# Token-major matmuls with 512-column weight slabs in paired ring slots

## The diff under test

A new `load_slab2` fills two neighbouring ring slots with one slab of 512 columns and returns both slots' trackers; it skips one slot if the next is odd. The output and down projections use it with 512-column matmuls and one 512-column addition per group. In the own pass V and G of a head become the two halves of one slab, filled by two DMAs: one 512-column group per tile, then the copy of V and the SiLU of G, with ticks after the 4th, 8th and 12th matmul and one at the end. The prefix pass keeps 256 columns for V. Apart from that, the first two slab loads of the kernel now also wait for the loads into the three input-tile buffers.

```diff
--- before.py
+++ after.py
@@ -218,6 +218,7 @@
         ring_modes[n_] = ([Hv(i * sz_, sz_ // 2) for i in range(n_)], [Buf() for _ in range(n_)],
                           [T.new_dsem("ring%d_%d" % (n_, i)) for i in range(n_)])
     cur_mode = [4]
+    first_slabs = [2]
     slab_ctr = [0]
 
     def switch_mode(n_new):
@@ -288,9 +289,26 @@
         slab_ctr[0] += 1
         ncols = sum(p[1] for p in pieces)
         view = ring_v[i][:, 0:kt * ncols].rearrange("p (k n) -> p k n", k=kt)
+        extra = []
+        if first_slabs[0] > 0:
+            first_slabs[0] -= 1
+            extra = P0B[0:3]
         for (src, n, c0) in pieces:
-            T.dma("pool", view[:, :, c0:c0 + n], src.rearrange("(k p) n -> p k n", p=128), ring_s[i], writes=[ring_b[i]])
+            T.dma("pool", view[:, :, c0:c0 + n], src.rearrange("(k p) n -> p k n", p=128), ring_s[i], reads=extra, writes=[ring_b[i]])
         return view, ring_b[i]
+
+    def load_slab2(pieces, kt):
+        assert cur_mode[0] == 4
+        ring_v, ring_b, ring_s = ring_modes[4]
+        if slab_ctr[0] % 2 == 1:
+            slab_ctr[0] += 1
+        i = slab_ctr[0] % 4
+        slab_ctr[0] += 2
+        ncols = sum(p[1] for p in pieces)
+        view = Hv(RING[i], 8192)[:, 0:kt * ncols].rearrange("p (k n) -> p k n", k=kt)
+        for (src, n, c0) in pieces:
+            T.dma("pool", view[:, :, c0:c0 + n], src.rearrange("(k p) n -> p k n", p=128), ring_s[i], writes=[ring_b[i], ring_b[i + 1]])
+        return view, [ring_b[i], ring_b[i + 1]]
 
     def mm(out, lhsT, rhs, start, stop, reads, bank, inc):
         T.op("pe", lambda e, out=out, lhsT=lhsT, rhs=rhs, start=start, stop=stop: e.matmul(out, lhsT=lhsT, rhs=rhs, start=start, stop=stop),
@@ -693,11 +711,22 @@
                     if h == 3:
                         e_stage(0)
                     vcol, gcol = VB + h * 256, GB + h * 256
-                slab, sb = load_slab([(w_in[:, vcol: vcol + 256], 256, 0)], KT)
-                proj_tm(slab, sb, tiles, lambda p, bk, ti, n: act(VS[hb][0:n, ti, :], p, AF.Copy, reads=[PB[bk]], writes=[B_VS[hb]]))
-                if not prefix:
-                    slab, sb = load_slab([(w_in[:, gcol: gcol + 256], 256, 0)], KT)
-                    proj_tm(slab, sb, tiles, silu_evac(lambda ti, n: S2[hb][0:n, ti, :], B_S2[hb]))
+                if prefix:
+                    slab, sb = load_slab([(w_in[:, vcol: vcol + 256], 256, 0)], KT)
+                    proj_tm(slab, sb, tiles, lambda p, bk, ti, n: act(VS[hb][0:n, ti, :], p, AF.Copy, reads=[PB[bk]], writes=[B_VS[hb]]))
+                else:
+                    slab, sbl = load_slab2([(w_in[:, vcol: vcol + 256], 256, 0), (w_in[:, gcol: gcol + 256], 256, 256)], KT)
+                    sev = silu_evac(lambda ti, n: S2[hb][0:n, ti, :], B_S2[hb])
+                    for ti, (t0, t1) in enumerate(tiles):
+                        n = t1 - t0
+                        bk = gb()
+                        for kt in range(KT):
+                            mm(ps[bk][0:n, 0:512], HT[:, kt, t0:t1], slab[:, kt, 0:512], kt == 0, kt == KT - 1, [B_HT] + sbl, bk, kt == KT - 1)
+                            if kt in (3, 7, 11) and n > 16:
+                                tick()
+                        act(VS[hb][0:n, ti, :], ps[bk][0:n, 0:256], AF.Copy, reads=[PB[bk]], writes=[B_VS[hb]])
+                        sev(ps[bk][0:n, 256:512], bk, ti, n)
+                        tick()
                 drain()
                 pending.append(attention(br, h, hb, prefix, elast, ebuf))
                 if not prefix:
@@ -751,23 +780,23 @@
     B_X1 = [Buf() for _ in range(9)]
     for ti, (t0, t1) in enumerate(OWN_TILES):
         T.dma("sp", X1[ti][0:t1 - t0, :], xo[t0:t1, :], x1_s[ti], writes=[B_X1[ti]])
-    def wout_group(slab, sb, cg, ti):
+    def wout_group(slab, sbl, cg, ti):
         t0, t1 = OWN_TILES[ti]
         n = t1 - t0
         bk = gb()
         for kt in range(KT):
-            mm(ps[bk][0:n, 0:256], MT[:, kt, t0:t1], slab[:, kt, :], kt == 0, kt == KT - 1, [B_MT, sb], bk, kt == KT - 1)
-        xs_ = X1[ti][0:n, cg * 256:(cg + 1) * 256]
-        tt(xs_, xs_, ps[bk][0:n, 0:256], ALU.add, [PB[bk], B_X1[ti]], [B_X1[ti]])
-
-    for cg in range(4):
-        slab, sb = load_slab([(w_out[:, cg * 256:(cg + 1) * 256], 256, 0)], KT)
+            mm(ps[bk][0:n, 0:512], MT[:, kt, t0:t1], slab[:, kt, :], kt == 0, kt == KT - 1, [B_MT] + sbl, bk, kt == KT - 1)
+        xs_ = X1[ti][0:n, cg * 512:(cg + 1) * 512]
+        tt(xs_, xs_, ps[bk][0:n, 0:512], ALU.add, [PB[bk], B_X1[ti]], [B_X1[ti]])
+
+    for cg in range(2):
+        slab, sbl = load_slab2([(w_out[:, cg * 512:(cg + 1) * 512], 512, 0)], KT)
         for ti in range(9):
-            wout_group(slab, sb, cg, ti)
-    slabs2 = [load_slab([(w_out[:, cg * 256:(cg + 1) * 256], 256, 0)], KT) for cg in range(4, 8)]
+            wout_group(slab, sbl, cg, ti)
+    slabs2 = [load_slab2([(w_out[:, cg * 512:(cg + 1) * 512], 512, 0)], KT) for cg in range(2, 4)]
     norm2_tile = norm_transpose(None, OWN_TILES, C_NFFN, from_x1=[(X1[i], B_X1[i]) for i in range(9)], only_setup=True)
     for ti in range(9):
-        for j, cg in enumerate(range(4, 8)):
+        for j, cg in enumerate(range(2, 4)):
             wout_group(slabs2[j][0], slabs2[j][1], cg, ti)
         if ti >= 1:
             norm2_tile(ti - 1)
@@ -799,22 +828,22 @@
                     sigmoid_to(FT[i], B_FT[i], ps[ba][:, 0:n], ba, n)
                     tt(FT[2 + i][:, 0:n], ps[ba][:, 0:n], FT[i][:, 0:n], ALU.mult, [PB[ba], B_FT[i]], [B_FT[2 + i]])
                     tt(ACTT[:, jt, t0:t1], FT[2 + i][:, 0:n], ps[bb][:, 0:n], ALU.mult, [B_FT[2 + i], PB[bb]], [B_ACTT])
-        def down_group(slab, sb, cg, ti):
+        def down_group(slab, sbl, cg, ti):
             t0, t1 = OWN_TILES[ti]
             n = t1 - t0
             bk = gb()
             for kt in range(11):
-                mm(ps[bk][0:n, 0:256], ACTT[:, kt, t0:t1], slab[:, kt, :], kt == 0, kt == 10, [B_ACTT, sb], bk, kt == 10)
-            xs_ = X1[ti][0:n, cg * 256:(cg + 1) * 256]
-            tt(xs_, xs_, ps[bk][0:n, 0:256], ALU.add, [PB[bk], B_X1[ti]], [B_X1[ti]])
-
-        for cg in range(8 if blk < 3 else 4):
-            slab, sb = load_slab([(w_fd[r0:r0 + 1408, cg * 256:(cg + 1) * 256], 256, 0)], 11)
+                mm(ps[bk][0:n, 0:512], ACTT[:, kt, t0:t1], slab[:, kt, :], kt == 0, kt == 10, [B_ACTT] + sbl, bk, kt == 10)
+            xs_ = X1[ti][0:n, cg * 512:(cg + 1) * 512]
+            tt(xs_, xs_, ps[bk][0:n, 0:512], ALU.add, [PB[bk], B_X1[ti]], [B_X1[ti]])
+
+        for cg in range(4 if blk < 3 else 2):
+            slab, sbl = load_slab2([(w_fd[r0:r0 + 1408, cg * 512:(cg + 1) * 512], 512, 0)], 11)
             for ti in range(9):
-                down_group(slab, sb, cg, ti)
+                down_group(slab, sbl, cg, ti)
 
     r0 = 3 * 1408
-    slabs3 = [load_slab([(w_fd[r0:r0 + 1408, cg * 256:(cg + 1) * 256], 256, 0)], 11) for cg in range(4, 8)]
+    slabs3 = [load_slab2([(w_fd[r0:r0 + 1408, cg * 512:(cg + 1) * 512], 512, 0)], 11) for cg in range(2, 4)]
     NFB = Fv(O_LATE, D); B_NFB = Buf()
     T.dma("sp", NFB, nfb, misc3_s, reads=B_FT, writes=[B_NFB] + B_FT)
     JN = Hv(O_LATE + 8192, D)
```

## What the kernel has to compute

```python
h = rmsnorm(x, norm_mix)
proj = h @ w_in                      # 2048 -> 11280
qa, ka, va, gdown, ga, qb, kb, vb, gb, mg = jnp.split(proj, offs, axis=-1)
...
o_a, sa = chunked_linear_attention(q, k, v, glog, s_gla, True)      # 4 heads, 128 x 256
o_a = rmsnorm(o_a) * silu(ga);  y_a = o_a @ w_gla_up
...
o_b, sb = chunked_linear_attention(qr, kr, vr, gr, s_ret, False)    # 4 heads, 256 x 256
o_b = head_layernorm(o_b) * silu(gb);  y_b = o_b @ w_ret_up
m = sigmoid(gate_a) * y_a + sigmoid(gate_b) * y_b
x = x + m @ w_out
x = x + (silu(h2 @ w_gate) * (h2 @ w_up)) @ w_down                  # h2 = rmsnorm(x), 2048 -> 5632 -> 2048
return rmsnorm(x, norm_final), sa, sb
```

## The kernel as it stood

| | |
|---|---|
| median of 3 runs | 2804.31 us (2803.58 to 2894.15) |
| the profiled execution's own time | 2803.63 us |
| its span | 2801.8 us, slowest of 8 cores (2771.7 to 2801.8) |
| PE matmul, weight loads | 86%, 54% of the span busy |
| VectorE, ScalarE, GpSimd | 34%, 32%, 8% |
| chain that ended last | PE 73%, DVE 9%, ACT 7%, issue 5%, DMA 4% |
| queue of the weight DMAs | 371,968 packets, 149.06 MB, 46.7% of 16 engines |

### Profiler output for the unedited kernel

How to read it: one execution, slowest core, us unless ns; L and a number is a source line. 1 busy time by engine, 2 the same in 40 slices (tenths; PEclk the granted TensorE clock), 3 DMA queues, 4 the chain that set the end, 5 groups by cost and what they waited for, 6 DMA issues and landing times.

```text
span 2801.8 us, 49243 instructions; the slowest of 8 cores (2771.7 to 2801.8 us)
## 1 busy us (share of the span) xinstructions
PE 2417.4 (86%) x17632; PEld 1504.8 (54%) x17632; DVE 957.9 (34%) x2080; ACT 890.1 (32%) x2130; POOL 225.9 (8%) x211
## 2 busy tenths in 40 slices
PE   4987668777687778749999987899999999999998
PEld 2655435545355445524444576545844774485466
DVE  4442453554634333332222224322322222232225
ACT  3233413435355444533433302232022102202213
POOL 0010000000000000001111100101000100000000
PEclk9998779888898899959999999999999999999999
DMA  8785546554656453456878591555645556465654
GB/s 191 108 124 57 105 79 110 133 122 106 136 102 136 76 86 69 78 97 62 74 69 75 82 171 15 79 73 58 83 64 61 73 71 76 55 82 68 76 78 143
DMA packets 442863, 252.54 MB, mean 90 GB/s; under 512 B 164288, under 2 KB 432080, under 8 KB 438352
## 3 DMA queue, kind: packets, MB, share of 16 engines
q0 software_dynamic: 371968, 149.06, 46.7%
q1 hardware_dynamic: 43008, 75.15, 8.8%
q10 hardware_dynamic: 27648, 25.18, 2.6%
HBM read 363.13 MB, written 35.26 MB: 142 GB/s over the span
## 4 chain that ended last, share of the span: by engine, by line
PE 73%; DVE 9%; ACT 7%; issue 5%; DMA 4%; DVEq 0%; ACTq 0%; SPq 0%; POOLq 0%
PE ps L296 73%; ACT arena L307 7%; DVE arena L310 4%; DVE arena L317 2%; DVE arena L313 2%; DMA arena<-xo 1%; DVE arena L618 1%; DMA arena<-cso 1%; DMA rs<-arena 1%; DVEq L132 0%; DMA arena<-sr 0%; DMA arena<-xp 0%; DMA arena<-w_out 0%; ACTq L132 0%; DMA arena<-w_fd 0%
## 5 line engine op out<-in xcount | busy, mean ns | idle before, releaser
L296 PE MATMUL ps<-arena 128*128 128x256 bf16 (+8 forms) x17632 | 2417.4, 295 | 375.2 <-DVE arena L317 126.3
L296 PEld LDWEIGHTS ps<-arena 128*128 128x128 bf16 (+3 forms) x17632 | 1504.8, 100 | 1287.5 <-issue 518.8
L307 ACT ACTIVATE arena<-arena 128x512 f32<-128x512 f32 (+11 forms) x1181 | 560.0, 477 | 632.7 <-DVE arena L310 243.5
L310 DVE TENSOR_TENSOR arena<-ps,arena 128x512 f32<-128x512 f32 (+7 forms) x700 | 346.8, 504 | 1027.7 <-ACT arena L307 608.2
L307 ACT ACTIVATE arena<-ps 128x256 bf16<-128x256 f32 (+6 forms) x721 | 287.1, 413 | 1231.9 <-PE ps L296 1224.6
L310 DVE TENSOR_TENSOR arena<-arena,ps 128x256 f32<-128x256 f32 (+3 forms) x492 | 218.5, 445 | 391.9 <-PE ps L296 351.5
L112 POOL DMA_DIRECT2D arena<-w_in x86 | 98.4, 1145 | 1235.7 <-PE ps L296 1180.0
L313 DVE SCALAR_TENSOR_TENSOR arena<-arena 128x256 f32<-128x256 f32 (+3 forms) x173 | 113.6, 656 | 168.6 <-ACT arena L307 168.1
L317 DVE TENSOR_SCALAR arena<-arena 16x256 bf16<-16x256 bf16 (+6 forms) x243 | 88.1, 368 | 61.8 <-ACT arena L307 60.9
L310 DVE TENSOR_TENSOR arena<-arena 128x16 bf16<-128x16 f32 (+2 forms) x160 | 93.3, 585 | 31.4 <-DMA arena<-cso 20.5
L313 DVE SCALAR_TENSOR_TENSOR arena<-arena,ps 128x256 f32<-128x256 f32 x192 | 83.1, 433 | 49.5 <-PE ps L296 31.7
(11 more groups left out here) (8 smaller groups left out, 6.4 us busy)
## 6 DMA issues: line engine op xcount, KB each, us to landing
arena<-w_in POOLq DMA_DIRECT2D x36, 1024.0 KB, 11.8
arena<-w_in POOLq DMA_DIRECT2D x48, 512.0 KB, 7.7
arena<-w_fd POOLq DMA_DIRECT2D x32, 704.0 KB, 8.9
arena<-w_fg POOLq DMA_DIRECT2D x20, 1024.0 KB, 9.5
arena<-w_fu POOLq DMA_DIRECT2D x20, 1024.0 KB, 14.3
arena<-xo SPq DMA_DIRECT2D x16, 1024.0 KB, 11.7
arena<-sr SPq DMA_DIRECT2D x128, 128.0 KB, 3.4
rs<-arena ACTq DMA_DIRECT2D x128, 128.0 KB, 3.3
```

What stands on the lines that cost most here:

```text
L296: T.op("pe", lambda e, out=out, lhsT=lhsT, rhs=rhs, start=start, stop=stop: e.matmul(out, lhsT=lhsT, rhs=rhs, start=start, stop=stop), rea ...
L307: T.op("act", lambda e, out=out, in_=in_, func=func, kw=kw: e.activation(out=out, in_=in_, func=func, **kw), reads=reads, writes=writes)
L310: T.op("dve", lambda e, out=out, in0=in0, in1=in1, op=op: e.tensor_tensor(out=out, in0=in0, in1=in1, op=op), reads=reads, writes=writes)
```

## Measured

Run time went up by 2.6%.

| | before | changed |
|---|---|---|
| median | 2805.12 us | 2878.32 us |
| ratio to before | 1 | 1.0258 (95% interval 1.0245 to 1.027) |
| span of the profiled run, slowest core | 2801.8 us | 2877.4 us |
| start to own pass, median of 8 cores | 354.5 us | 355.7 us |
| own pass (first cso load to last gp store) | 882.4 us | 950.1 us |

The account below looks back on a forecast made before the run. TensorE was taken to bound the output and down projections; -25 (fused pairs) - 20 (ScalarE eased) + 18 (tails) + 4 (first down slabs) + 8 (GLA slabs) = -15 us gave 2789 us, between 2748 and 2830 us.

Parts of the forecast that it names:

- Spreading the SiLU over a tile twice as long should ease ScalarE, 20 us less: Own pass, V and G: three SiLU passes per G tile spread over longer tiles, about 20 us less beyond the matmul saving.
- The ceiling of this term: Own pass: a V and G pair saves up to 74 ns, 85 us in all, if running like query and key matmuls.
- 25 us less from 3312 fused pairs at 7.4 ns: Output and down projections (2160 pairs) and own pass (1152): 7.4 ns saved per fused pair, about 25 us less.
- 18 us more in the two tails: Last w_out and w_fd slabs, hidden by one tile: waits about 16 and 12 us instead of 4.9 and 4.7.
- The 4 us forecast for the first down slab of each block: Down projection: the first slab of each block may add 1 us, four times.
- 8 us more in the GLA heads from later slabs: Own pass, GLA heads: V and G slab loads only behind the last head's, about 2 us more, four times.
- nothing from the delayed first slabs: Kernel start: delaying the first slab loads was counted as costing nothing.
- The strongest way to slower: Own pass: loads of two 11.8 us pieces not hidden, 10 us in each of eight heads, 2865 us; slower by over 2%: 0.05.

## Afterwards

### Why the prediction was wrong

The forecast was 15 us faster, 2789 us; the kernel became 2.6% slower, 2878.32 against 2805.12 us.

**The main cause is where the SiLU of G stands.** With V and G of a tile in one 512-column group, every tile ends with the V copy and the SiLU's exp, ln, exp on ScalarE and its multiply on VectorE in one piece, in the in-order programs of both engines, ahead of the attention or sample step of the head before. TensorE then waits at that step's small matmuls: in the slowest core of each kernel its idle time before the one-column matmuls of the sample steps rose from 89.7 to 121.0 us, before the 128-column ones, most of them the attention's, from 69.8 to 80.8 us. With only these four steps moved, one pass behind each inner tick of the next tile and everything else as changed, the own pass fell from 950.1 to 863.4 us (882.4 us before the change) and the kernel took 2789.4 and 2792.24 us. With the SiLU left out it took 837.7 us changed and 826.6 us before, so the SiLU costs 112 us in one order and 56 us in the other. Which of the two engines' queues carries more of it was not separated, nor whether it is the splitting of the SiLU or its distance from the tile's end that gives the time back.

**"Spreading the SiLU over a tile twice as long should ease ScalarE, 20 us less": this step failed, with the wrong sign.** The passes were not spread. Twice the matmul time per SiLU halves ScalarE's load in the G tiles, but the three passes still follow each other without a gap (0.84 us for copy and exp, 0.92 us for ln and exp), and now do so in the tiles where the attention steps run: in a retention head 38 of the 45 attention and sample steps ran ahead of the first SiLU before, and 23 do now. ScalarE is busy 388 of 888 us in this pass: what counts is how long one step's chain waits in the queue, not the load. Instead of saving 20 us it cost 112.4 - 55.8 = 56.6 us. With V and G of a tile in turn but still 256 columns wide, the pass took 917.7 us, where V for all tiles and then G for all tiles, from the same paired slab, took 891.4 us: about 26 us come with the order alone. The rest, in the last three GLA heads nearly all of their loss, comes only with the wide group too, for a reason that stays open. The ceiling of this term, 74 ns a pair and 85 us in all, was read too high as well. It set 150 ns for a 256-column matmul against 226 ns for a wide one, from a stretch that reaches 306 us into the gated merge. In the own pass alone the two cost 146 ns (336.6 us over 2304) and 253 ns (194.5 us over 768), which makes 39 ns a pair and 45 us.

**"25 us less from 3312 fused pairs at 7.4 ns": the price was right at full clock, not its reach.** A 512-column matmul still took 218.6 ns. In the own pass the 1152 pairs should have given 8.5 us; without the SiLU the pass was 11 us longer instead, near the 9.0 us that the paired slab alone cost, so the saving doesn't show. Behind the merge TensorE's busy time fell from 1144.1 to 1134.4 us (medians of the cores), 9.7 us where 2160 pairs make 16. With more idle time the granted clock fell, in the own pass from 0.86 to 0.83, and the busy time there rose by 17 us with 1152 fewer matmuls. The Trainium skill, TensorE: Matmul & The Clock Gate, section "A second HAM failure mode: psum-queue depth-cycling", tells of a kernel that cycles through PSUM banks, where frequent short idle times between groups of matmuls make the gate swing between its two levels. This case's rows agree: the lost clock came with longer waits and returned (0.86, as before) when the SiLU was spread and they went.

**"18 us more in the two tails": near in size, but from other waits.** TensorE's waits in the changed kernel after the merge:

```profile
PE ps L314 <- DMA arena<-w_out: 24.1, 2, 12.6
...
PE ps L314 <- DMA arena<-w_fd: 8.8, 1, 8.8
...
PE ps L314 <- DMA arena<-w_fu: 2.4, 1, 2.4
PE ps L314 <- DMA arena<-w_fg: 2.1, 1, 2.1
```

For w_out the forecast had one wait of 16 us; there are two, 12.7 us at the tail and 11.4 us for the second slab. Its load started only at the end of the merge, at 1664 us, together with those of the nine input tiles, and took 43.3 us to land, where the median of the four w_out slabs was 19.5 us (20 forecast). For w_fd it had 12 us. A w_fd slab of twice the bytes landed in 10.8 us where one of half its size took 8.9 us, not in the 14 us worked out from w_in; so the wait is 8.8 us. Together the four are 37.4 us against 9.6 us before: 28 us more, where 22 were forecast. The 4 us forecast for the first down slab of each block did not come; 4.5 us came before gate and up slabs instead. Less the 9.7 us of busy time and some shorter waits for VectorE, output projection to end took 11.5 us more.

**"8 us more in the GLA heads from later slabs" and "nothing from the delayed first slabs" about held**: with the 256-column order put back and the paired slab kept, the own pass was 9.0 us longer than before, 6.0 us of it (the median of the cores) in waits for slabs, and it started at 355.7 us instead of 354.5.

The strongest way to slower was named as the slab loads of the own pass, at 2865 us. The size was near and the mechanism wrong: the paired slab, loads and all, cost 9 us. The range ended at 2830 us because the order of the evacuations was only ever weighed as a gain.

### What to carry to other kernels

When small dependent steps are laid between large matmuls, look at what each in-order engine has to finish before the next small step, not at its load. Fusing two groups to save matmuls also merges their evacuations; put a multi-pass evacuation behind several steps, a pass at each, and the wide group can pay: here 863 against 950 us of the pass. A slab of two slots also waits longer where the loop needs all slabs at once: 12.7 instead of 4.9 us in the tail of the output projection, 8.8 instead of 4.7 us in that of the down projection.

### What the runs showed of the hardware

Doubling the row width of a w_fd slab (704 to 1408 KB) raised its time to landing from 8.9 to 10.8 us only, while for w_in the step from 512 to 1024 KB cost 4.1 us before (7.7 to 11.8 us). And the same VectorE and ScalarE work, with fewer matmuls, left TensorE's granted clock at 0.83 instead of 0.86 in the own pass: waits of a few us each cost their own time, 51 us in the median of the cores, and TensorE was busy 21 us longer besides.
